# Key and value buffers per block, a diagonal mask by split value products, and sums of squares on DVE in an eight-core encoder layer

**Trace summary.** The page is one execution under the profiler, slowest core; times in us unless marked ns, Lnnn a source line. Parts: engine busy times, 40 slices in busy tenths (PEclk is TensorE's granted clock), DMA queues, the critical chain, the costliest instruction groups (busy, mean ns, idle before and its releaser), DMA issues.

```text
span 2698.3 us, 37334 instructions; the slowest of 8 cores (2676.3 to 2698.3 us)
## 1 busy us (share of the span) xinstructions
PE 2153.5 (80%) x10992; PEld 1003.9 (37%) x10992; DVE 892.7 (33%) x1204; ACT 1130.7 (42%) x2101; POOL 493.7 (18%) x1013
## 2 busy tenths in 40 slices
PE   4673111466997898889889988998989998999999
PEld 0121011242453443435334533453435444444444
DVE  0014115436344432434243424242334233322221
ACT  0113431123334323523553376237823785259720
POOL 0004120052151032015001500150015000320000
PEclk8875555677998999989989999999989999999999
DMA  6969877848437626664655375536554666356444
GB/s 210 302 216 274 266 258 249 263 152 274 152 134 245 233 101 191 206 218 142 206 180 198 134 215 176 208 134 203 183 204 145 207 192 216 103 164 188 134 162 151
DMA packets 194451, 525.47 MB, mean 195 GB/s; under 512 B 54248, under 2 KB 98891, under 8 KB 175052
## 3 DMA queue, kind: packets, MB, share of 16 engines
q1 hardware_dynamic: 165968, 489.43, 56.3%
q10 hardware_dynamic: 28288, 33.64, 3.6%
HBM read 434.85 MB, written 88.15 MB: 194 GB/s over the span
## 4 chain that ended last, share of the span: by engine, by line
PE 62%; DMA 12%; DVE 7%; issue 5%; POOL 5%; SPq 4%; ACT 3%; ACTq 1%; DVEq 0%; POOLq 0%
PE ps L1089 20%; PE ps L1104 10%; PE ps L1252 8%; PE ps L1280 7%; PE ps L1297 5%; POOL ST L892 3%; DMA FR<-w_ffn_in 3%; DVE CH L1763 2%; PE ps L1128 2%; DMA KH<-s_k_p 2%; PE ps L1234 2%; SPq L621 2%; SPq L567 2%; PE ps L1073 2%; DMA KH<-w_in 2%
## 5 line engine op out<-in xcount | busy, mean ns | idle before, releaser
L1499 ACT ACTIVATE CH<-ps 128x512 bf16<-128x512 f32 (+3 forms) x1176 | 632.4, 560 | 328.5 <-PE ps L1252 294.9
L1089 PE MATMUL ps<-HF,FR 128*128 128x512 bf16 (+1 forms) x3168 | 664.9, 367 | 19.0 <-DVE UT L1655 8.1
L1104 PE MATMUL ps<-FR,AT 128*128 128x512 bf16 (+1 forms) x1452 | 482.7, 391 | 26.0 <-DVE HA L1612 17.7
L1252 PE MATMUL ps<-QT,KH 96*128 96x512 bf16 (+1 forms) x1024 | 355.2, 372 | 129.3 <-DMA KH<-s_k_s 92.2
L1089 PEld LDWEIGHTS ps<-HF,FR 128*128 128x128 bf16 x3168 | 293.5, 101 | 350.8 <-issue 47.4
L1280 PE MATMUL ps<-CH,VH 128*128 128x512 bf16 (+1 forms) x1024 | 353.2, 366 | 13.8 <-ACT CH L1499 13.8
L1763 DVE RECIPROCAL CH<-ps 64x512 f32<-64x512 f32 (+1 forms) x72 | 219.2, 3044 | 416.9 <-PE ps L1280 416.2
L1378 ACT ACTIVATE SG<-ps 128x512 f32<-128x512 f32 (+1 forms) x198 | 110.0, 556 | 448.2 <-PE ps L1089 443.1
L1623 DVE TENSOR_TENSOR AT<-ps,SG 128x512 bf16<-128x512 f32 (+1 forms) x198 | 126.4, 639 | 385.5 <-PE ps L1089 374.3
L892 POOL TENSOR_TENSOR ST<-ST,CF 128x1 f32<-128x1 f32 (+5 forms) x181 | 245.6, 1357 | 27.1 <-POOL ST L889 0.4
L889 POOL TENSOR_SCALAR ST<-ST 128x1 f32<-128x1 f32 (+5 forms) x181 | 47.4, 262 | 973.2 <-ACT CH L1478 270.0
(11 more groups left out here) (152 smaller groups left out, 2006.7 us busy)
## 6 DMA issues: line engine op xcount, KB each, us to landing
FR<-s_ffn_in SPq DMA_DIRECT2D x99, 1024.0 KB, 5.2
FR<-s_ffn_out SPq DMA_DIRECT2D x64, 768.0 KB, 6.7
FR<-s_ffn_out SPq DMA_DIRECT2D x64, 640.0 KB, 5.2
CH<-x_p SPq DMA_DIRECT2D x48, 512.0 KB, 6.7
FR<-w_ffn_in SPq DMA_DIRECT2D x40, 512.0 KB, 8.0
WC<-s_wout SPq DMA_DIRECT2D x9, 2048.0 KB, 8.4
FR<-w_ada SPq DMA_DIRECT2D x11, 1536.0 KB, 12.2
XO<-y_p SPq DMA_DIRECT2D x56, 256.0 KB, 5.3
```

What stands on the lines that cost most here:

```text
L1089: ins = e.matmul(PS[b](0, 128, 0, (1, B.NQ)), lhsT=FR(0, 128, base + kc * 512 + part * 256 + (j % 2) * 128, (1, 128)), rhs=HF(0, 128, kc * ...
L1104: ins = e.matmul(PS[b](0, B.rows, 0, (1, 512)), lhsT=AT(0, 128, j * TB + tts[i] * B.rows, (1, B.rows)), rhs=FR(0, 128, base + (j - OCH[c][ ...
L1252: ins = e.matmul(PS[b](0, rk, s_ * NQ + c0, (1, NQ - c0)), lhsT=keys(B, h, kt, rk), rhs=QT(0, 96, h * TB + c0, (1, NQ - c0)), start=True, ...
L1499: e.activation(out=CHb(0, rk, B_PT + ((B.u0 + u) % 4) * 512 + c0, (1, ncol)), in_=PS[b](0, rk, c0, (1, ncol)), func=AF.Exp, scale=SCALE).t ...
```

**Old kernel.**

| | us |
|---|---|
| runs, median of 3 (lowest, highest) | 2705.63 (2701.03, 2845.17) |
| profiled execution | 2699.85 |
| its span, first to last instruction, slowest core (core 3) | 2698.3 |
| spans of the eight cores | 2676.3 to 2698.3 |
| PE, ACT, DVE, POOL busy | 2153.5, 1130.7, 892.7, 493.7 |
| mean granted clock of PE, core 3 | 0.888 |
| memory traffic | 525.47 MB, 195 GB/s |

**Computes.**

```python
h = rmsnorm(x, norm1_g) * (1 + sc1) + sh1
u, v, c_q, c_kv, k_r = split(h @ w_in)                  # 512 | 512 | 384 | 256 | 32
y_a = gelu(u) * (ws_masked @ gelu(v) + b_s)             # per 128-token chunk, 4 groups
q = concat(rmsnorm64(..), rope(rmsnorm32(..)))          # 8 heads of 96, from rmsnorm(c_q) @ w_uq
k, v = keys and values of 8 heads from rmsnorm(c_kv) @ w_ukv and the rotated k_r
mask = (k_pos // 64) <= (q_pos // 64)                   # block-causal, chunks of 64
y_b = softmax(where(mask, q @ k.T * 96**-0.5, min)) @ v
x = x + g1 * (concat(y_a, y_b) @ w_out)
h2 = rmsnorm(x, norm2_g) * (1 + sc2) + sh2
x = x + g2 * ((silu(gate) * up) @ w_ffn_out)            # gate, up = split(h2 @ w_ffn_in), 2816 each
```

**Change tried.**

1. **Buffers.** A block has as many key buffers as fit into `KH` (`nk`: 3 in block 0, then from block 2 on 8, 7, 4, 3, 2, 2, 2) and value buffers in `VH` (`nv`: 3, then 4, 4, 4, 3, 2, 2, 2). The first `nk` and `nv` are loaded in the block's own projections, behind the fourth chunk of FFN weights (block 0: by ACT, ahead of its projections); a later head's keys are asked for at unit (h-nk+1)G-1, when the last scores of head h-nk are written.
2. **Mask.** From block 2 on POOL sets nothing to zero. The value product of a diagonal tile becomes two: all 128 keys for the columns from c0+64 on, and the lower 64 keys for the first 64 columns. Block 1, whose first tile is a diagonal one, keeps the memset and its wait.
3. **Sums of squares.** For blocks 3 to 8 (`own_sums`) DVE multiplies the x tile by itself into `SG` and reduces it; POOL's root scales by 1/D. Blocks 1 and 2 stay with ACT.
4. **Order.** The scaling is an entry of its own ("xn"), behind the last chunk of an FFN pass or ten products ahead of it; "xs" costs 0 from block 2 on, and two tiles stand together.

```diff
+        self.own_sums = n > 2
+        self.nk = min(8, 7168 // (self.past * 128)) if self.past else 0
+        self.nv = min(4, 10752 // (self.past * 192)) if self.past else 0
...
+    sums = [[("xs", t, 0), ("xs", t + 1, 0)] if nx else [] for t in (0, 2)]
+    norm = [[("xn", t, 0), ("xn", t + 1, 0)] if nx else [] for t in (0, 2)]
+    late = [("xr", t, 0) for t in range(min(2, BL[n].NT))] + [("t1", i, 0) for i in range(4) if nx]
     out = [("xl", 0, 0), ("xl", 1, 0)] if nx else []
...
+    if not o:
+        return out + sums[0] + norm[0] + [("xl", 2, 0), ("xl", 3, 0)] + sums[1] + norm[1] + late
+    out += o[0] + sums[0] + last[0] + norm[0] + o[1][:6]
     out += [("xl", 2, 0), ("xl", 3, 0)] if nx else []
...
+    out += o[1][6:] + last[1]
+    if len(o) == 2:
+        return out + sums[1] + norm[1] + late
+    out += o[2][:18] + sums[1] + o[2][18:] + norm[1] + last[2] + late + o[3] + last[3]
...
-    cost = [{"o": 1, "t1": 3, "xs": 3}.get(e[0], 0) for e in E]
+    cost = [{"o": 1, "t1": 3, "xs": 3 if n < 2 else 0}.get(e[0], 0) for e in E]
...
+    if B.past:
+        out += [((h - B.nk + 1) * B.G - 1, "k", h) for h in range(B.nk, 8)]
+        out += [(2 * (p - B.nv + 1) * B.G + 1, "v", p) for p in range(B.nv, 4)]
...
                 for k in range(2, NJ // 2):
                     ring_gu(n - 1, k)
+                    if k == 3 and B.past:
+                        q.wait_ge(S["st_k"], 64 + 16 * (n - 1))
+                        q.wait_ge(S["st_vb"], 256 + 64 * (n - 1))
+                        for h in range(B.nk):
+                            load_keys(e, q, n, h)
+                        for p in range(B.nv):
+                            load_values(e, q, n, p)
...
-                if not B.s and gi >= G - 4:
+                if n == 1 and gi >= G - 4:
...
-                if not B.s and gi >= G - 4:
-                    q.wait_ge(S["g_mz"], B.m0 + 4 * h + gi - (G - 4) + 1)
+                if n == 1:
+                    q.wait_ge(S["g_mz"], 4 * h + gi + 1)
                 pb = B_PT + ((B.u0 + u) % 4) * 512
+                if n > 1 and gi >= G - 4:
+                    kt, rk, c0 = grp[0]
+                    e.matmul(PS[b](0, 128, c0 + 64, (1, NQ - c0 - 64)), lhsT=values(B, h, kt, 128),
+                             rhs=CHb(0, 128, pb + c0 + 64, (1, NQ - c0 - 64)), start=False, stop=False)
+                    grp = [(kt, 64, c0)]
...
+            e.tensor_tensor(out=sq, in0=x, in1=x, op=ALU.mult).then_inc(S["v_sq1"], 1)
+            q.wait_ge(S["v_sq1"], 2 * i + 1)
+            e.tensor_reduce(out=ST(0, B.rows, 160 + t, (1, 1)), in_=sq, axis=AX.X, op=ALU.add).then_inc(S["v_sq1"], 1)
```

More of the change, by code:

```diff
@@ L321, in kv_plan @@
 def kv_plan():
-    where, cnt = {}, {("k", 0): 0, ("k", 1): 0, ("v", 0): 0, ("v", 1): 0}
+    where, cnt = {}, {}
     for B in BL:
         if B.past:
[L326 to L332, removed]
+            for kind, count, nb in (("k", 8, B.nk), ("v", 4, B.nv)):
+                for i in range(count):
+                    cnt[kind, i % nb] = cnt.get((kind, i % nb), 0) + 16
+                    where[kind, B.n, i] = (i % nb, cnt[kind, i % nb])
     return where
@@ L352 @@
 g_vb g_tab a_cs g_cs g_cb g_kr0 g_kr1 g_kf a_qsq a_ksq v_qrd v_krd g_qs g_ks g_q0 g_q1
-a_sq1 g_rs1 v_xn1 a_sq2 g_rs2 v_xn2
+a_sq1 v_sq1 g_rs1 v_xn1 a_sq2 g_rs2 v_xn2
 lg_cb la_sq lv_rd lg_rs lg_kf
@@ L902, in root_in @@
         def root_in(n, t):
-            q.wait_ge(S["a_sq1"], BL[n].c4 + t + 1)
-            rsqrt(BL[n].rows, 164 + t, 160 + t, 1, S["g_rs1"])
+            if BL[n].own_sums:
+                q.wait_ge(S["v_sq1"], 2 * (BL[n].c4 + t + 1 - BL[3].c4))
+            else:
+                q.wait_ge(S["a_sq1"], BL[n].c4 + t + 1)
+            rsqrt(BL[n].rows, 164 + t, 160 + t, 1, S["g_rs1"], 1.0 / D if BL[n].own_sums else 1.0)
         root_in(0, 0)
@@ L1431, in act_program @@
                 late_fi(N_FI)
-                load_keys(e, q, 0, 0)
-                load_values(e, q, 0, 0)
+                for h in range(B.nk):
+                    load_keys(e, q, 0, h)
+                for p in range(B.nv):
+                    load_values(e, q, 0, p)
             for s in range(NT + 3):
@@ L1505, in act_program @@
                 for kind, a, z in b_fill(n, u):
-                    if kind == "xs":
+                    if kind == "xs" and not BL[n + 1].own_sums:
                         sum_in(n + 1, a)
@@ L1751, in dve_program @@
                         out_add(n - 1, a, z[1])
-                    elif kind == "xs":
+                    elif kind == "xs" and BL[n + 1].own_sums:
+                        sum_in(n + 1, a)
+                    elif kind == "xn":
                         scale_in(n + 1, a)
```

45 lines of the change are left out of this document (19 added, 26 removed).

**After the run.** The edit saved 3.8% of the run time.

The changed kernel takes 0.9623 times the time before (95% interval 0.9548 to 0.9697): faster. Its two undisturbed executions took 2605.50 and 2597.25 us against 2701.03 and 2705.63. Core 3 is again the slowest.

What follows compares the result with a forecast made beforehand. PE bounds late blocks' attention, ACT close behind; block 0 is held by a loop through SP, with DVE and DMA as floors. Terms -25 -42 +43 -25 +3 = -46, less 1 us overlap: -45, so 2699.85 becomes 2655 us, range 2612 to 2694.

Steps and rivals of the forecast that it cites:

- the keys' term: Attention of block 0 and blocks 2 to 7: more buffers and early loads remove key waits, -25 and -42 us.
- The term of +43 us: Diagonal value products, blocks 2 to 8: 224 splits at 0.19 us each for changes between 128 and 64 rows.
- Rival 1: Diagonal value products: weights are loaded ahead also for 64 rows, so the split is free; 2612 us, 12%.
- Sums of squares on DVE: Blocks 2 to 8: ACT relieved of 24 tiles, POOL, ACT and norm waits shrink, -25 us (bounds -10 and -32).
- VectorE ahead of FFN products: Blocks 2 and 3: two tiles' sums on DVE delay the addition freeing the next FFN pass's bank, +3 us.
- Rival 2: Waits only change name: block 0 stays DMA-bound, attention starts wait for FFN weights; 2687 us, 18%.
- Rival 3: Block 0 and key-wait gains at their far ends, plus all 29 us of POOL, ACT and norm waits; 2627 us, 10%.
- Rival 4: Split products idle PE and the granted clock falls in half of 56 heads, slower than before; 2739 us, 5%.

Runs made afterwards that it cites:

- e5_buffers_alone: Kernel before with only the key and value buffers and their early loads in the projections; memset mask, ScalarE sums and old filler order stay: 2631.2 us, ratio 0.9729.
- e7_128_rows: Changed kernel with each split's second product over 128 rows instead of 64, which leaves part of the diagonal mask out: 2570.4 us, ratio 0.9507.
- e3_sums_act: Changed kernel with the sums of squares of blocks 3 to 8 back on ScalarE, buffers, order and split kept: 2607.8 us, ratio 0.9684.
- e9_order_alone: Changed kernel with GpSimd's memset mask and ScalarE sums back, so only the buffers and the new filler order remain: 2574.4 us, ratio 0.954.
- e13_order_old_keys: Kernel before with the new filler order alone; keys, mask and sums as before: 2646.6 us, ratio 0.9826.
- e1_memset: Changed kernel with the split undone: GpSimd's memset and one 128-row product in blocks 2 to 8, buffers, order and VectorE sums kept: 2585.4 us, ratio 0.9594.

**Why the prediction was right and where it was not.**

**Keys.** The term of the prediction was -25 for block 0 and -42 for blocks 2 to 7. That their sum nearly held (70 for 67) is luck: one share was 8 us too large and the other 11 too small. Block 0 gave 17 by the keys; the other 14 of its 32 us came by the new order, in which the norm's place is what the traces show. The prediction named it in half a sentence ("DVE's first conversion also no longer stands behind the first norm") and put it into the keys' term; it didn't see that with the keys on time the second norm, behind the loads of x, would be the place that holds the stage. Its bytes were right: 25.7 MB foreseen, 25.9 moved, at 298 GB/s and not 320. One wait it had far too small: ACT, which was to wait "some 3 us" for the third x tile, stood there for 23.0 us in the changed kernel, and PE for 17.6 behind it. That this cost the stage little is argued from its DMA share of 0.95 and not tested by itself. In blocks 2 to 7 the 36.1 us of waits went, and some 4 came back as waits for FFN weights (7.8 us in e5_buffers_alone against 4.0), as put down. The rest, 53 - 36 + 4 = 21 us, is for the most part the clock, for which I had counted 9 from windows like the earlier trace rows. The windows over whole stages say more: over those of blocks 2 to 7 PE is busy for 628.0 us before and 608.6 in e5_buffers_alone, with 2986 products recorded in both. Blocks 4 and 5, before and in e5_buffers_alone:

```profile
1292.00:1412.00 120.00, 98.78 (x468) 44.94 (x466) 45.44 (x37) 74.81 (x137) 8.04 (x40) 0.93 0.66 199
1552.00:1683.00 131.00, 113.30 (x528) 50.35 (x525) 45.18 (x37) 92.73 (x169) 7.73 (x40) 0.93 0.63 193
```

```profile
1249.00:1358.00 109.00, 94.53 (x463) 43.69 (x461) 45.12 (x37) 74.41 (x137) 7.83 (x40) 0.97 0.59 183
1498.00:1618.00 120.00, 106.14 (x529) 48.62 (x527) 45.54 (x37) 92.67 (x169) 7.54 (x40) 0.99 0.58 180
```

PE is busy for 4 and 7 us less with the same products, as the granted clock rose from 0.93 to 0.97 and 0.99.

**Split.** The term of +43 us (0.19 each) was near: 0.18 each by e7_128_rows, 37 us in all by e3_sums_act against e9_order_alone. The step from its rows to its figure is looser than it looks: 0.34 and 0.33 us less 0.213 are gaps of 0.13 and 0.12 us, not 0.09 to 0.11, and would have given some 55. Block 8 was to take 6 us more and took 4, as the kernels with the memset are 2 us longer there than with 128-row products, for a cause that stays open. Rival 1, by which the split is free, is refuted.

**The step that failed** is the one headed "Sums of squares on DVE", -25 us. It put 29 us of waits (POOL 15.4, ACT 9, norm 4.8) down to ScalarE's sums and to the memset, took 22 of them and 3 for the clock, bounds 10 and 32. Two things were wrong in it. First, whose term it was: what gained was the order of the fillers, of which this step made a subordinate clause. By e9_order_alone and e13_order_old_keys the order is worth 51 and 47 us by itself, 16 and 10 of it in block 0. It removes 16 of the 20 us of POOL waits without touching the memset, and 11 of the 17.7 us for HA, a line of the waits that the prediction never read. Which part of the new order does it (the place of the sums, the norm as an entry of its own, the cost 0 of "xs") no run takes apart. Second, what the named edits are worth: VectorE's sums cost 12 us beside the memset and gave 9 beside the split, the split's removal of POOL waits was worth next to nothing once the order had removed them (3.3 us are left in e9_order_alone). With the sums on VectorE they are back (23.4 us in e1_memset), and there the split costs 15 us in place of 37. The norm's waits in blocks 2 to 7, moreover, add up to 4.3 us by block, not 4.8, which leaves its sum of 29 as it is. Along the runs from before over e5_buffers_alone, e9_order_alone and e3_sums_act to after, the ratios give keys -73, order -51, split +39, sums -16: -101 us. By the stages, what the sum of the prediction lacked is 7 us in block 0 (32 for 25), 11 in the key term, 22 in order and sums together (35 + 9 = 44 for 25 - 3) and 6 in the split (37 for 43); 3 more lie between the stages.

**VectorE ahead of FFN products**, +3 us: PE's waits for `out_add` (XO, L1662) are 1.8 us in block 2 and 1.1 in block 3, and none before. The size is right, but 1.5 us of it stand in e9_order_alone too, where no sum is on VectorE. And a place of this kind was there unseen: GpSimd in blocks 2 and 3, with 56.4 us of waits for VectorE's sum in block 2 of the changed kernel, behind which PE no longer stands, as no memset is behind them. So split and sums belong together in this change, and neither was needed: e9_order_alone has neither and is faster.

**The other rivals.** Rival 2 had the waits change their name: in block 0 they partly did, but at 298 GB/s and not near the 241 of before, and the waits for FFN weights came back with 4 us and not 15. Rival 1's time (2612) is the nearest to the measured one, but by luck: its mechanism is the one refuted above. Rival 3, both gains at their far ends (2627), is 21 us above. Rival 4 is the clock: it didn't fall, 1.00 in the window of block 8, with the 32 splits in it.

**What to carry to other kernels.**

Price an edit of the order by itself, and in every line of the waits whose releaser it moves, also where the text of the change speaks of something else; a wait that is put down to a short instruction (a memset of 0.15 us) is often that of what stands ahead of it in its queue. After a wait of PE count the clock from windows over the whole stage, not from the 10 us behind it. A product over fewer rows of the array was cheap in columns here and dear in switches (0.18 us for the pair): where its rows can be filled with zeros, or a wait for the mask is hidden, leave the rows alone.

**What the runs showed of the hardware.**

A 64-row product between 128- and 96-row ones cost 0.18 us in two gaps, while 128-row products in its place followed each other without one (e7_128_rows), so a second matmul instruction in itself cost nothing that could be measured. A semaphore wait of PE that had long been met cost nothing either: 224 of them changed no stage by over 0.5 us. With its DMA engines at 0.95 and 0.96 over a whole stage of 84 to 87 us, block 0 moved 298 GB/s (after) and 305 (e9_order_alone), while the full stretch of the earlier trace rows had shown 356: a short stretch is no rate for a stage.
